# Rotary exchange of halves by ScalarE copies instead of TensorE products, in a two-layer hybrid decoder

## The chip, the cores and the metric

The kernel runs on one core of one Trainium2 chip. The metric is the device time of one execution in microseconds (us), given as the median of several runs. The engines are called PE or TensorE (matrix products), DVE or VectorE, ACT or ScalarE, POOL or GpSimd, and SP (the queue that issues the weight loads).

## What is computed

Two decoder layers over 256 tokens of 2048 features, in f32. The first layer mixes with a gated delta rule and a recurrent unit, the second with sliding-window attention; each layer then attends to 256 memory tokens and applies a gated MLP. The change touches the second layer's attention alone: 32 query heads and 8 key heads of 64 features, each normed, scaled by a gain and rotated by its position:

```python
def apply_rope(x, cos, sin):
    x1, x2 = jnp.split(xf, 2, axis=-1)           # 32 and 32 of a head's 64 features
    c, s = cos[:, :, None, :], sin[:, :, None, :]
    return jnp.concatenate([x1 * c - x2 * s, x2 * c + x1 * s], axis=-1)
...
    q = apply_rope(rmsnorm(q.reshape(bsz, s, SWA_HEADS, SWA_HD), q_norm), cos, sin)
    k = apply_rope(rmsnorm(k.reshape(bsz, s, SWA_KV_HEADS, SWA_HD), k_norm), cos, sin)
...
    sc = einsum(q, k over two blocks of 128 keys) * (SWA_HD ** -0.5), masked to a band of 128
    p  = softmax with one learned sink per head
```

The rotation needs, beside x itself, x with the two halves of a head exchanged and one of them negated.

## The kernel before

Weights are streamed in pieces of 512 rows by 256 columns. SP loads a piece to `w_raw` (four buffers), ScalarE rounds it to a high part `w_hi` (line 574), VectorE subtracts to get the low part `w_lo` (line 1029), and TensorE multiplies both with the activations, 24 products of 256 columns in a piece (lines 1720 to 1722). ScalarE and VectorE split three pieces ahead (AHEAD). Four pieces make a group of 256 output columns, that is 256 features by 256 tokens, kept as 128 partitions by 2 by 256: two heads of 64 lie on the partitions, and two such pairs side by side.

Each engine has its own program, written out in the order of a loop over the piece number t. At every t it handles its piece and then its share of the side work in a function `swa_side(t)`, so an instruction runs when those written ahead of it on its engine have run and its semaphores stand. ScalarE and VectorE each do the split of piece t + 3 first.

In the key and value stage (16 pieces) groups 0 and 1 are keys. A key group is evacuated to `norm_raw` by VectorE (line 1039), squared by ScalarE (662), its squares summed per head by TensorE (2000), and normed and gained by VectorE with n_out as the signal. TensorE then multiplied `norm_raw` with a 128x128 constant of ones and minus ones ("rot", line 2220), VectorE combined the result with sine and cosine (1586 to 1588) into `kT`, and TensorE exchanged the two key heads of a partition pair by another constant ("swap", line 2324), which ScalarE copied to `kT_swapped` (1003). The value groups that follow use the same `norm_raw` and are turned by TensorE (1702).

In the query stage (32 pieces, eight groups, the last side work reaching into the output projection) group g runs at t = 4g+3 and on: VectorE evacuates it and ScalarE squares it at t = 4g+3. At t = 4g+4 TensorE multiplies `norm_raw` with a constant that holds exchange, sign, gain and scale (`q_rotm`, line 2244) and sums the squares (2251), ScalarE takes logarithm and exponential for the norm (982, 983), and VectorE, behind its split, does the three rotary operations (1636 to 1638) into `q_rot`. At t = 4g+5 TensorE waits for `q_rot`, writes the band mask (2260 to 2262) and the scores (2270) to PSUM, VectorE takes maxima (1601 to 1604), ScalarE the exponentials (968). VectorE divides by the sums at t = 4g+6 and, ahead of its split, at t = 4g+7 (1614). At t = 4g+8 TensorE turns the probabilities in the middle of a piece (1702), ScalarE copies them out (957), and at t = 4g+10 TensorE multiplies them with the values (2284 to 2286).

Of the kernel before, what the change touches and what calls it, by code (L numbers as in the profile page):

```python
# [26 lines left out]
ALU = mybir.AluOpType  # L27
# [3 lines left out]
P = 128  # L31
TOK = 256
# [11 lines left out]
SWA_HD = 64  # L44
# [58 lines left out]
def constants():  # L103
# [21 lines left out]
    put("swap", row == (col + 64) % P)  # L125
    rot = np.zeros((P, P))
    for m in range(P):
        if m % 64 < 32:
            rot[m + 32, m] = -1.0
        else:  # L130
            rot[m - 32, m] = 1.0
    put("rot", rot)

# [41 lines left out]
def trunk(nc, a, out):  # L175
    ctx = ExitStack()
    with ctx:
# [82 lines left out]
        with s2:  # L260
# [34 lines left out]
            q_cos, q_rotm = ang[:, 0, :], ang[:, 1, 0:P]  # L295
# [85 lines left out]
        rot_done, kT_done, ksw_done, ksw_ready = sem("rot_done"), sem("kT_ready"), sem("k_swap_done"), sem("k_swap_ready")  # L381
# [177 lines left out]
        def _(act):  # L559
# [381 lines left out]

            def swa_rope(ni, g, t):

                if t == 3:
                    head_square(ni, g, nraw[:], nsq[:])
                if t == 4:
                    head_rstd(ni, B[0][:], nr[:], SWA_HD)

            def swa_side(t):
# [24 lines left out]
                if g < 8 and t == 4 * g + 3:  # L974
                    swa_rope(N_ROPE + 2 + g, GROUP[SWQ] + g, 3)
                g = (t - 4) // 4
# [15 lines left out]
            for t in range(16):  # L992
# [6 lines left out]
                if t in (4, 8):  # L999
                    swa_rope(N_ROPE + g - 1, 0, 4)  # L1000
                if t in (8, 12):
                    act.wait_ge(ksw_done, g - 1)
                    nc.scalar.copy(kTs[:, 2 * (g - 2):2 * g - 2, :], B[2][:].rearrange("p (k c) -> p k c", k=2)).then_inc(ksw_ready, 1)
# [15 lines left out]
        def _(dve):  # L1019
# [548 lines left out]
            def rope(t, ni, gi, n, dst, gain, sem_out):  # L1568
# [14 lines left out]
                if t == 7:  # L1583
                    dve.wait_ge(rot_done, r + 1)
                    dve.wait_ge(trig_ready, 2)
                    v.tensor_tensor(two(nsq[:]), two(B[1][:]), sinb[:].unsqueeze(1).to_broadcast([P, 2, TOK]), ALU.mult)
                    link(v.tensor_tensor(two(nraw[:]), two(nraw[:]), cosb[:].unsqueeze(1).to_broadcast([P, 2, TOK]), ALU.mult))
                    v.tensor_tensor(dst, two(nraw[:]), two(nsq[:]), ALU.add).then_inc(sem_out, 1)
# [34 lines left out]
            def swa_side(t):  # L1623
# [7 lines left out]
                if t >= 4 and g < 8 and t == 4 * g + 4:  # L1631
                    ni = N_ROPE + 2 + g
                    dve.wait_ge(rot_done, g + 3)
                    if g:
                        dve.wait_ge(s_done, g)
                    v.tensor_tensor(two(nr[:]), two(B[1][:]), sinb[:].unsqueeze(1).to_broadcast([P, 2, TOK]), ALU.mult)
# [23 lines left out]
            for t in range(16):  # L1660
# [10 lines left out]
                if t == 13:  # L1671
# [3 lines left out]
                    v.tensor_scalar(q_rotm, c_("rot"), gain, SWA_HD ** -0.5, ALU.mult, ALU.mult)  # L1675
# [19 lines left out]
        def _(pe):  # L1695
# [392 lines left out]
            def common(layer):  # L2088
# [10 lines left out]
                def mixout(t, between=None):  # L2099
# [3 lines left out]
                    if third and q == 0:  # L2103
                        pe.wait_ge(q_rot, 8)
# [110 lines left out]
            def rope(t, ni):  # L2215
                if t == 4:
                    head_ss(ni, nsq, B[0], c_("half"))
                if t == 7:
                    pe.wait_ge(n_out, ni + 1)
                    mm(B[1][:], c_("rot"), nraw[:], start=True, stop=True).then_inc(rot_done, 1)  # L2220
# [13 lines left out]
            def swa_side(t):  # L2234
                g = (t - 4) // 4
                if t >= 4 and g < 8 and t == 4 * g + 4:
                    ni = N_ROPE + 2 + g
                    pe.wait_ge(group_evac, GROUP[SWQ] + g + 1)
                    if g:
                        pe.wait_ge(q_rot, g)  # L2240
                    else:
                        pe.wait_ge(q_tables, 1)
                        pe.wait_ge(sv_ready, 2)
                    mm(B[1][:], q_rotm, nraw[:], start=True, stop=True).then_inc(rot_done, 1)
# [64 lines left out]
            for t in range(16):  # L2309
# [8 lines left out]
                if t in (7, 11):  # L2318
                    rope(7, N_ROPE + g - 1)
                if t in (8, 12):  # L2320
                    pe.wait_ge(kT_done, g - 1)
                    if g == 3:
                        pe.wait_ge(ksw_ready, 1)
                    mm(B[2][:], c_("swap"), kTt[:, 2 * (g - 2):2 * g - 2, :], start=True, stop=True).then_inc(ksw_done, 1)
# [29 lines left out]
```

## Time and profile before

| | |
|---|---|
| median of 3 runs | 2558.13 us (2555.41 to 2571.73) |
| span of the profiled execution | 2569.1 us |
| PE busy | 2537.0 us, 99% |
| PE weight load busy | 2289.2 us, 89% |
| DVE busy | 1762.8 us, 69% |
| ACT busy | 1139.6 us, 44% |
| POOL busy | 50.0 us, 2% |
| chain of work that ended last | PE 93%, DVE 4%, ACT 1%, issue 1% |
| granted TensorE clock, mean | 0.997 |

A row of a timeline gives the start in us from the span's start, how long the instruction (or a run of equal ones, "x2") lasted, engine, line of the program, operation, and output and inputs. Instructions of one engine overlap at their ends, so the start of the next one tells when an engine gives way. A matrix product of plain f32 operands shows as two instructions.

### The profile page before, as it was taken

What the parts mean: (1) busy time and instruction counts of PE and PEld (TensorE: products, weight loads), DVE (VectorE), ACT (ScalarE), POOL (GpSimd) and SP (SyncE); (2) the same over time, 40 slices, a digit from 0 to 9 for tenths busy, and PEclk for the clock granted to TensorE, in tenths of its full rate; (3) what the DMA queues carried; (4) which work ended last, traced back from release to release, by engine and by line L of the source; (5) the groups of instructions that cost most, each with busy time, mean ns of one, the idle gap of its engine ahead of it and who ended that gap; (6) DMA issues with size and microseconds to landing.
All of it is one profiled execution on the core that took longest, in us unless ns stands there. A gap on an engine that the chain in (4) does not pass through costs nothing.

```text
span 2569.1 us, 44977 instructions
## 1 busy us (share of the span) xinstructions
PE 2537.0 (99%) x17587; PEld 2289.2 (89%) x17587; DVE 1762.8 (69%) x2501; ACT 1139.6 (44%) x1515; POOL 50.0 (2%) x58
## 2 busy tenths in 40 slices
PE   8999999999999999999999999999999999999999
PEld 7999999999988888888888899998888888888888
DVE  6676667666777756775678767776777567765774
ACT  5444554345444434443444445544444334433443
POOL 2000000010000000000000000010000000000000
PEclk9999999999999999999999999999999999999999
DMA  7444444555456655656566543353555655655654
GB/s 216 126 121 128 124 123 132 159 181 170 150 178 191 190 192 181 196 186 194 176 196 187 179 146 107 124 181 124 171 178 182 196 186 182 188 188 174 194 188 148
DMA packets 428441, 432.38 MB, mean 168 GB/s; under 512 B 13802, under 2 KB 425747, under 8 KB 428304
## 3 DMA queue, kind: packets, MB, share of 16 engines
q1 hardware_dynamic: 423776, 422.46, 52.9%
q0 software_dynamic: 2304, 5.85, 0.8%
q8 instruction: 101, 1.65, 0.3%
q10 hardware_dynamic: 2224, 2.11, 0.3%
q14 instruction: 36, 0.29, 0.0%
HBM read 428.27 MB, written 2.10 MB: 168 GB/s over the span
## 4 chain that ended last, share of the span: by engine, by line
PE 93%; DVE 4%; ACT 1%; issue 1%; DMA 0%; SPq 0%; DVEq 0%; ACTq 0%
PE stream L1735 38%; PE stream L1736 19%; PE stream L1720 9%; PE stream L1722 9%; PE stream L1721 9%; PE bank L1839 1%; PE bank L1702 1%; DVE w_lo L1029 1%; ACT w_hi L574 1%; DVE lru_x L1084 0%; PE stream L1943 0%; PE bank L1904 0%; DVE q_buf L1084 0%; PE bank L2270 0%; PE bank L1768 0%
## 5 line engine op out<-in xcount | busy, mean ns | idle before, releaser
L1029 DVE TENSOR_TENSOR w_lo<-w_raw,w_hi 128x1024 fp32r<-128x1024 f32 x800 | 963.7, 1222 | 489.8 <-ACT w_hi L574 486.5
L574 ACT CAST w_hi<-w_raw 128x1024 fp32r<-128x1024 f32 x800 | 836.3, 1049 | 760.6 <-PE stream L1736 606.9
L1735 PE MATMUL stream<-h,w_hi 128*128 128x512 f32 x2816 | 986.2, 396 | 0.0
L1736 PE MATMUL stream<-h,w_lo 128*128 128x256 f32 x2816 | 785.5, 279 | 0.0
L1735 PEld LDWEIGHTS stream<-h,w_hi 128*128 128x128 f32 x2816 | 528.6, 188 | 127.3
L1736 PEld LDWEIGHTS stream<-h,w_lo 128*128 128x128 f32 x2816 | 530.3, 188 | 0.1
L1735 PE MATMUL stream<-act,w_hi 128*128 128x512 f32 x1408 | 494.0, 396 | 0.0
L1720 PE MATMUL stream<-h,w_hi 128*128 128x256 f32 x1536 | 457.8, 298 | 1.8 <-DVE w_lo L1029 1.8
L1722 PE MATMUL stream<-h,w_lo 128*128 128x256 f32 x1536 | 437.9, 285 | 0.0
L1721 PE MATMUL stream<-h,w_hi 128*128 128x256 f32 x1536 | 437.8, 285 | 0.0
L1736 PE MATMUL stream<-act,w_lo 128*128 128x256 f32 x1408 | 392.8, 279 | 0.0
L1735 PEld LDWEIGHTS stream<-act,w_hi 128*128 128x128 f32 x1408 | 264.3, 188 | 63.3
L1720 PEld LDWEIGHTS stream<-h,w_hi 128*128 128x128 f32 x1536 | 297.7, 194 | 16.1 <-issue 11.4
L1721 PEld LDWEIGHTS stream<-h,w_hi 128*128 128x128 f32 x1536 | 297.9, 194 | 4.0 <-issue 3.6
L1722 PEld LDWEIGHTS stream<-h,w_lo 128*128 128x128 f32 x1536 | 297.6, 194 | 0.0
L1736 PEld LDWEIGHTS stream<-act,w_lo 128*128 128x128 f32 x1408 | 265.2, 188 | 0.0
L1720 PE MATMUL stream<-act,w_hi 128*128 128x256 f32 x592 | 170.3, 288 | 0.0
L1722 PE MATMUL stream<-act,w_lo 128*128 128x256 f32 x592 | 167.6, 283 | 0.0
L1721 PE MATMUL stream<-act,w_hi 128*128 128x256 f32 x592 | 167.5, 283 | 0.0
L1449 DVE TENSOR_TENSOR ffn_cross<-stream,ffn_cross 128x512 f32<-128x512 f32 x88 | 60.9, 692 | 97.8 <-ACT ffn_cross L911 97.8
L911 ACT COPY ffn_cross<-stream 128x512 f32<-128x512 f32 x88 | 51.7, 587 | 154.0 <-PE stream L1736 154.0
L1720 PEld LDWEIGHTS stream<-act,w_hi 128*128 128x128 f32 x592 | 113.6, 192 | 0.8 <-issue 0.5
(425 smaller groups left out, 2010.3 us busy)
## 6 DMA issues: line engine op xcount, KB each, us to landing
w_raw<-in_ffn_in_w SPq DMA_DIRECT2D x352, 512.0 KB, 4.5
w_raw<-in_ffn_out_w SPq DMA_DIRECT2D x176, 512.0 KB, 3.5
w_raw<-in_hyb_in_w SPq DMA_DIRECT2D x96, 512.0 KB, 3.9
w_raw<-in_swa_in_w SPq DMA_DIRECT2D x48, 512.0 KB, 3.5
w_raw<-in_xkv_w SPq DMA_DIRECT2D x32, 512.0 KB, 3.5
w_raw<-in_hyb_out_w SPq DMA_DIRECT2D x32, 512.0 KB, 4.3
w_raw<-in_swa_out_w SPq DMA_DIRECT2D x32, 512.0 KB, 3.6
w_raw<-in_xq_w SPq DMA_DIRECT2D x16, 512.0 KB, 4.0
```

The lines of the kernel that those rows point to most:

```text
L574: nc.scalar.copy(whi[:, k], raw[:, n % NRAW]).then_inc(hi_split, 1)
L911: nc.scalar.copy(two(frt[:, t // 4]), wide(g0 + t // 4)[:, :, TOK:512]).then_inc(ffn_right, 1)
L1029: v.tensor_tensor(wlo[:, k], raw[:, n % NRAW], whi[:, k].bitcast(F32), ALU.subtract).then_inc(lo_split, 1)
L1449: v.tensor_tensor(two(frt[:, t // 4]), both[:, :, 0:TOK], two(frt[:, t // 4]), ALU.add).then_inc(group_evac, 1)
L1702: return nc.tensor.transpose(o, i, ident)
L1720: mm(o, whi[:, k, kk, w], src[:, kt, 0, :], start=first, stop=False, skip_group_check=True)
L1721: mm(o, whi[:, k, kk, w], src[:, kt, 1, :], start=False, stop=False, skip_group_check=True)
L1722: last = mm(o, wlo[:, k, kk, w], src[:, kt, 0, :], start=False, stop=final, skip_group_check=True)
L1735: mm(bank[:, m, :], whi[:, k, kk, w], src[:, kt, :, :], start=(q == 0 and kk == 0), stop=False, skip_group_check=True)
L1736: last = mm(bank[:, m, 0:TOK], wlo[:, k, kk, w], src[:, kt, 0, :], start=False, stop=(q == last_q and kk == len(kts) - 1), skip_group_chec ...
L1839: last = mm(bank[rows, o + u * CHUNK:o + u * CHUNK + CHUNK], lhs[rows, s], rhs[rows, s], start=True, stop=True)
```

## The change

The constants "rot" and "swap" and the three kinds of products that read them or `q_rotm` go, with their waits on TensorE. ScalarE writes the exchanged and signed halves of `norm_raw` to `norm_r` in four activations of 32 partitions by 512 columns (`half_turn`): for keys at t = 6 and 10 of the key stage, after the norm, and for queries at t = 4g+3, right behind the square. The swapped key heads are two copies of 64 partitions. The gain of the queries, which stood in `q_rotm`, goes into a second sine table `q_sin`, for which four copies of one column turn the gain. VectorE's first rotary operation reads `norm_r` instead of PSUM.

```diff
+            def half_turn(dst, src, done):
+                for to, sign in ((0, -1.0), (32, 1.0), (64, -1.0), (96, 1.0)):
+                    fro = to + (32 if sign < 0 else -32)
+                    last = f(dst[to:to + 32], src[fro:fro + 32], ACT.Copy, scale=sign)
+                last.then_inc(done, 1)
...
             def swa_rope(ni, g, t):
                 if t == 3:
                     head_square(ni, g, nraw[:], nsq[:])
+                if t == 6:
+                    act.wait_ge(n_out, ni + 1)
+                    half_turn(nr, nraw, halves_turned)
...
                 if g < 8 and t == 4 * g + 3:
                     swa_rope(N_ROPE + 2 + g, GROUP[SWQ] + g, 3)
+                    if g:
+                        act.wait_ge(q_rot, g)
+                    half_turn(nr, nraw, halves_turned)
...
+                if t in (6, 10):
+                    swa_rope(N_ROPE + g - 1, 0, 6)
                 if t in (8, 12):
-                    act.wait_ge(ksw_done, g - 1)
-                    nc.scalar.copy(kTs[:, 2 * (g - 2):2 * g - 2, :], B[2][:].rearrange("p (k c) -> p k c", k=2)).then_inc(ksw_ready, 1)
+                    act.wait_ge(kT_done, g - 1)
+                    for to, fro in ((0, 64), (64, 0)):
+                        last = nc.scalar.copy(kTs[to:to + 64, 2 * (g - 2):2 * g - 2, :], kTt[fro:fro + 64, 2 * (g - 2):2 * g - 2, :])
+                    last.then_inc(ksw_ready, 1)
+                if t == 12:
+                    for to, fro in ((0, 32), (32, 0), (64, 96), (96, 64)):
+                        last = nc.scalar.copy(q_gain_turned[to:to + 32], pcol("swa_q_norm", 0)[fro:fro + 32])
+                    last.then_inc(gain_turned, 1)
...
-                    dve.wait_ge(rot_done, g + 3)
+                    dve.wait_ge(halves_turned, g + 3)
                     if g:
                         dve.wait_ge(s_done, g)
-                    v.tensor_tensor(two(nr[:]), two(B[1][:]), sinb[:].unsqueeze(1).to_broadcast([P, 2, TOK]), ALU.mult)
+                    v.tensor_tensor(two(nr[:]), two(nr[:]), q_sin.unsqueeze(1).to_broadcast([P, 2, TOK]), ALU.mult)
...
-                    v.tensor_scalar(q_rotm, c_("rot"), gain, SWA_HD ** -0.5, ALU.mult, ALU.mult)
+                    dve.wait_ge(gain_turned, 1)
+                    v.tensor_scalar(q_sin, sinb[:], q_gain_turned, SWA_HD ** -0.5, ALU.mult, ALU.mult)
...
-                if t == 7:
-                    pe.wait_ge(n_out, ni + 1)
-                    mm(B[1][:], c_("rot"), nraw[:], start=True, stop=True).then_inc(rot_done, 1)
...
-                    pe.wait_ge(group_evac, GROUP[SWQ] + g + 1)
-                    if g:
-                        pe.wait_ge(q_rot, g)
-                    else:
-                        pe.wait_ge(q_tables, 1)
+                    if g == 0:
                         pe.wait_ge(sv_ready, 2)
-                    mm(B[1][:], q_rotm, nraw[:], start=True, stop=True).then_inc(rot_done, 1)
...
-                if t in (7, 11):
-                    rope(7, N_ROPE + g - 1)
-                if t in (8, 12):
-                    pe.wait_ge(kT_done, g - 1)
-                    if g == 3:
-                        pe.wait_ge(ksw_ready, 1)
-                    mm(B[2][:], c_("swap"), kTt[:, 2 * (g - 2):2 * g - 2, :], start=True, stop=True).then_inc(ksw_done, 1)
```

On ScalarE, around t = 4g+3 and 4g+4 of a query group, this stood in a row before (`w_hi` is the split of a weight piece, `norm_sq` the square of the query group, `probsT` the copies of the turned probabilities, `log1p` the logarithm and exponential of the norm):

```order
L970 ACTIVATE softmax_small<-softmax_small 128x4
L574 CAST w_hi<-w_raw 128x1024
L662 ACTIVATE norm_sq<-norm_raw 128x512
L574 CAST w_hi<-w_raw 128x1024
L957 COPY probsT<-bank 128x512 x2
L957 COPY probsT<-stream 128x512
L982 ACTIVATE log1p<-bank,bias_consts 128x8
L983 ACTIVATE log1p<-log1p 128x8
```

And now (line numbers are those of the changed kernel):

```order
L972 ACTIVATE softmax_small<-softmax_small 128x4
L566 CAST w_hi<-w_raw 128x1024
L654 ACTIVATE norm_sq<-norm_raw 128x512
L938 ACTIVATE norm_r<-norm_raw 32x512 x4
L566 CAST w_hi<-w_raw 128x1024
L959 COPY probsT<-bank 128x512 x2
L959 COPY probsT<-stream 128x512
L987 ACTIVATE log1p<-bank,bias_consts 128x8
L988 ACTIVATE log1p<-log1p 128x8
```

The four activations of `half_turn` (line 938) came in between the square and the next split; the order of the rest is the same.

On ScalarE in the key stage, from the split at t = 4 to the second pair of key copies, this stood before:

```order
L574 CAST w_hi<-w_raw 128x1024
L669 ACTIVATE norm_r<-bank,bias_consts 128x512
L670 ACTIVATE norm_r<-norm_r 128x512
L574 CAST w_hi<-w_raw 128x1024 x3
L662 ACTIVATE norm_sq<-norm_raw 128x512
L574 CAST w_hi<-w_raw 128x1024
L669 ACTIVATE norm_r<-bank,bias_consts 128x512
L670 ACTIVATE norm_r<-norm_r 128x512
L1003 COPY kT_swapped<-bank 128x512
L574 CAST w_hi<-w_raw 128x1024 x4
L1003 COPY kT_swapped<-bank 128x512
```

And now, from the two splits at t = 5 and 6:

```order
L566 CAST w_hi<-w_raw 128x1024 x2
L938 ACTIVATE norm_r<-norm_raw 32x512 x4
L566 CAST w_hi<-w_raw 128x1024
L654 ACTIVATE norm_sq<-norm_raw 128x512
L566 CAST w_hi<-w_raw 128x1024
L661 ACTIVATE norm_r<-bank,bias_consts 128x512
L662 ACTIVATE norm_r<-norm_r 128x512
L1011 COPY kT_swapped<-kT 64x512 x2
L566 CAST w_hi<-w_raw 128x1024 x2
L938 ACTIVATE norm_r<-norm_raw 32x512 x4
L566 CAST w_hi<-w_raw 128x1024 x2
L1011 COPY kT_swapped<-kT 64x512 x2
```

The half turns stand ahead of the splits of t = 7 and t = 11, and each key copy became two.

On TensorE at t = 4g+4 of a query group this stood before:

```order
L1722 MATMUL stream<-h,w_lo 128x256
L2244 MATMUL bank<-norm_raw,angle 128x512
L2251 MATMUL bank<-cst,norm_sq 128x2 x4
L1720 MATMUL stream<-h,w_hi 128x256
L1721 MATMUL stream<-h,w_hi 128x256
```

And now:

```order
L1736 MATMUL stream<-h,w_lo 128x256
L2255 MATMUL bank<-cst,norm_sq 128x2 x4
L1734 MATMUL stream<-h,w_hi 128x256
L1735 MATMUL stream<-h,w_hi 128x256
L1736 MATMUL stream<-h,w_lo 128x256
```

The exchange product is gone and the sums of squares follow the piece directly. VectorE's order is the same in both, its split ahead of the three rotary operations.

## Rows read from the trace of the kernel before

**Rows 1.** Stretch table, query stage: stretch, length, busy us per engine, clock, DMA share, GB/s.
```profile
core 0: us, PE busy (x) PEld busy (x) DVE busy (x) ACT busy (x) POOL busy (x), PEclk, DMA share, GB/s
1620.00:1640.00 20.00, 20.00 (x172) 18.47 (x172) 15.49 (x32) 11.62 (x34) 0.00 (x0) 1.00 0.35 108
```
**Rows 2.** Timeline of TensorE, one query group.
```profile
1625.57 1.02 PE L2244 MATMUL bank<-norm_raw,angle 128*128 128x512 f32 x2
1626.43 0.95 PE L2251 MATMUL bank<-cst,norm_sq 128*128 128x2 f32 x8
...
1630.19 0.40 PE L2260 MATMUL bank<-act 128*128 128x512 f32 x1
```
**Rows 3.** Timeline of VectorE, the same group and the start of the next.
```profile
1622.42 1.22 DVE L1029 TENSOR_TENSOR w_lo<-w_raw,w_hi 128x1024 fp32r<-128x1024 f32 x1
1623.56 0.69 DVE L1039 TENSOR_TENSOR norm_raw<-stream,rstd 128x512 f32<-128x512 f32 x1
...
1625.88 1.23 DVE L1029 TENSOR_TENSOR w_lo<-w_raw,w_hi 128x1024 fp32r<-128x1024 f32 x1 [0.31 <-ACT w_hi L574]
1627.02 0.69 DVE L1636 TENSOR_TENSOR norm_r<-bank,sin 128x512 f32<-128x512 f32 x1
...
1628.95 0.16 DVE L1043 SCALAR_TENSOR_TENSOR log1p<-bank,log1p 128x8 f32<-128x8 f32 x1
...
1641.38 1.22 DVE L1029 TENSOR_TENSOR w_lo<-w_raw,w_hi 128x1024 fp32r<-128x1024 f32 x1
```
**Rows 4.** Timeline of ScalarE, the same group.
```profile
1624.28 0.63 ACT L662 ACTIVATE norm_sq<-norm_raw 128x512 f32<-128x512 f32 x1 [2.50 <-DVE norm_raw L1039]
1624.82 1.03 ACT L574 CAST w_hi<-w_raw 128x1024 fp32r<-128x1024 f32 x1
...
1627.42 0.27 ACT L982 ACTIVATE log1p<-bank,bias_consts 128x8 f32<-128x8 f32 x1
```
**Rows 5.** Timeline of VectorE, first query group.
```profile
1511.81 1.23 DVE L1029 TENSOR_TENSOR w_lo<-w_raw,w_hi 128x1024 fp32r<-128x1024 f32 x1 [1.63 <-ACT w_hi L574]
...
1527.87 1.22 DVE L1029 TENSOR_TENSOR w_lo<-w_raw,w_hi 128x1024 fp32r<-128x1024 f32 x1
```
**Rows 6.** Timeline of TensorE, scores of the first and last group, first turned probabilities.
```profile
1516.68 0.40 PE L2260 MATMUL bank<-act 128*128 128x512 f32 x1
...
1528.01 1.09 PE L1702 MATMUL bank<-cst,scores 128*128 128x128 f32 x8 [1.48 <-DVE scores L1614]
...
1649.14 0.40 PE L2260 MATMUL bank<-act 128*128 128x512 f32 x1
```
**Rows 7.** Timeline of ScalarE, two neighbouring squares of the first layer.
```profile
54.90 0.61 ACT L690 ACTIVATE gdn_work<-k_buf 128x512 f32<-128x512 f32 x1
55.42 1.03 ACT L574 CAST w_hi<-w_raw 128x1024 fp32r<-128x1024 f32 x1
```
**Rows 8.** Groups of VectorE by shape: busy us, mean ns of one, idle before.
```profile
L1313 DVE TENSOR_TENSOR v_new<-u,bank 64x256 f32<-64x256 f32 x12 | 5.0, 418 | 11.5 <-PE bank L1926 11.4
...
L1241 DVE TENSOR_TENSOR gdn_work<-cst,gdn_work 128x256 f32<-128x256 f32 x4 | 1.7, 418 | 0.0
```
**Rows 9.** Timeline of VectorE, key stage.
```profile
1466.49 2.35 DVE L1029 TENSOR_TENSOR w_lo<-w_raw,w_hi 128x1024 fp32r<-128x1024 f32 x2
1469.67 0.69 DVE L1586 TENSOR_TENSOR norm_sq<-bank,sin 128x512 f32<-128x512 f32 x1 [0.83 <-PE bank L2220]
...
1471.72 0.69 DVE L1039 TENSOR_TENSOR norm_raw<-stream,rstd 128x512 f32<-128x512 f32 x1
...
1481.10 2.35 DVE L1029 TENSOR_TENSOR w_lo<-w_raw,w_hi 128x1024 fp32r<-128x1024 f32 x2
...
1486.71 0.69 DVE L1039 TENSOR_TENSOR norm_raw<-stream,rstd 128x512 f32<-128x512 f32 x1
```
**Rows 10.** Timeline of TensorE, key stage.
```profile
1473.18 1.10 PE L2000 MATMUL bank<-norm_sq,cst 128*128 128x512 f32 x2 [0.68 <-issue]
1474.11 1.02 PE L2324 MATMUL bank<-kT,cst 128*128 128x512 f32 x2
...
1491.06 0.60 PE L1702 MATMUL bank<-cst,norm_raw 128*128 128x128 f32 x4
```

## What I expect, and why

> **What bounds the kernel now.** I read the stretch table first, around the sliding-window attention. In a stretch of 20 us of the query stage TensorE is busy for all 20, VectorE for 15.5 and ScalarE for 11.6, at a granted clock of 1.00 [rows 1]. So TensorE is the bound, but a busy share does not say by how much. For that I read the timelines of one group of four query pieces (the groups repeat to within 0.01 us). On TensorE the removed product stands between two pieces: it starts at 1625.57 and the next work at 1626.43, so one product holds TensorE for 0.86 us [rows 2]. Then I followed what must be ready when the group's score products start (S = 1630.19 [rows 2]), and found a ring through three engines:
> - VectorE starts the low split of a weight piece (E = 1622.42) straight behind the second half of the softmax division, then evacuates the query group from 1623.56 [rows 3]. ScalarE squares that result from 1624.28 and takes up the next high split at 1624.82 [rows 4]. VectorE's low split of that piece waits for it and starts at 1625.88; the three rotary operations start at 1627.02 and the next VectorE work at 1628.95 [rows 3].
> - The rotated queries are thus there at 1628.95. The hand-over to TensorE costs about 0.14 us: in the first group VectorE is through with the division at 1527.87 [rows 5], and TensorE, which had waited 1.48 us for it, starts at 1528.01 [rows 6]. So TensorE could start at 1629.09, and starts at 1630.19: a slack of 1.10 us.
> - From S on, scores, maximum, exponentials and division take until the next E at 1641.38 [rows 3], 11.19 us, and most of that is one engine waiting for another.
>
> The ring without TensorE's pieces lasts (1629.09 - 1622.42) + 11.19 = 17.86 us; TensorE's own work in a group lasts 1641.38 - 1622.42 = 18.96. So the group is bound by TensorE by only 1.10 us. Whatever is put into the ring counts in full beyond that.
>
> **Removed.** Twelve products of 0.86 us: eight for queries, two for key rotation, two for the key halves. That is 10.3 us of TensorE time, all of it on the path as long as TensorE stays the bound. VectorE's first rotary operation reads SBUF instead of PSUM; the other two read SBUF already and all three together take 1.93 us, so I put the difference at nothing.
>
> **Added, its price.** A half turn is four ScalarE activations of 32 partitions by 512 columns. The trace of before has none on fewer than 128 partitions. Two neighbouring squares of 128x512 from SBUF start at 54.90 and give way at 55.42, 0.52 us [rows 7]; the square of the query group starts at 1624.28 and gives way at 1624.82, 0.54 [rows 4]. I take 0.53 each. Does a quarter of the partitions cost less? On VectorE 64x256 takes 418 ns [rows 8], and 128x256 takes 418 too [rows 8], so columns set it there; I take the same for ScalarE. Four copies: 2.12 us. Bounds from both sides: a quarter of that, 0.53, if cost went by partitions; 4 x 1.03 = 4.1, the price of the 1024-column cast [rows 4], if moving between partitions ran at half speed.
>
> The Trainium skill, page "ScalarE: Activation LUTs", section "What ACT_TABLE_LOAD costs", gives an activation with immediate operands as 186 ns plus 0.833 ns a column, with 93 ns of overlap between neighbours, and no partitions in it. By that an estimate is 0.52 us for one and 2.08 for four, which would move the sum below by 0.4 us; it also speaks against the rival of cheap copies. No row of before shows it on 32 partitions.
>
> **Query groups.** In the new order the four copies stand on ScalarE between the square and the high split. Behind them queue that split, then the copies of the turned probabilities; VectorE's low split waits for the high split, and the rotary operations stand behind the low split although their own input is ready earlier. So the copies enter the ring in full. New ring: 17.86 + 2.12 = 19.98 us, against 18.96 - 0.86 = 18.10 of TensorE work. TensorE, ready for the scores 0.86 us earlier, waits about 1.9 us for the rotated queries in every group, and the group gets 1.02 us longer. What hides the removed products then is this wait; they give nothing here.
> - First group: the low split starts at 1511.81 [rows 5]; with 2.12 of delay, 1.14 of split (1625.88 to 1627.02), 1.93 of rotary work and 0.14 the scores start at 1517.14 instead of 1516.68 [rows 6]: +0.46.
> - Seven more groups: 7 x 19.98 = 139.86 us to the last scores, where before they stand at 1649.14 [rows 6], 132.46 behind the first: +7.40.
> - Together +7.86 us. After the last scores both kernels have the same work and nothing returns the delay.
>
> The copies of probabilities are through at 1627.42 before [rows 4] and 2.12 later now, 1629.54; the scores start at 1631.21 (1629.09 + 2.12) and do not wait for them. The copy's own wait, for the previous group's rotated queries, is met long before.
>
> **Key stage.** Four products go: -3.44 us if nothing waits. What is late next: the half turn waits for the normed keys (1466.49 [rows 9]) and runs to 1468.67; the high split of a piece is behind it (1.06, from 1624.82 to 1625.88), then the low split (1.14), then rotary work (1469.67 to 1471.72, 2.05 [rows 9]), then the evacuation of the second key group at 1472.92 instead of 1471.72 [rows 9]. The head sum on TensorE waits for its square: before it starts at 1473.18 after a wait, 1.46 behind the evacuation [rows 10]; now at 1474.38. It lasts 0.93, to 1474.11 [rows 10]; there the key-half product of 0.86 falls away. TensorE's pieces go on at 1475.31, where before it was 1474.97: +0.34. The five pieces up to the value transposes last 14.37 us (1491.06 [rows 10] less 1474.97, less two products of 0.86), so they end at 1489.68. By then the second half turn decides: normed keys at 1481.10 [rows 9] plus 1.20 plus 0.53 (two key copies of 64 partitions in place of one), so 1482.83; copies, splits and rotary work as above bring the next evacuation to 1489.26 (1486.71 before [rows 9]) and the value transposes to 1490.01, 0.75 behind it (its 0.69 [rows 3] and the hand-over). Before they start at 1491.06 [rows 10]. The stage gains 1.05 us of its 3.44.
>
> At nothing: the four copies of the gain column and the wider sine table, in a stretch where ScalarE and VectorE wait for TensorE (at most 2.1 us, which would still be ahead of the piece that needs the split behind them); the constants are 256 columns shorter, loaded at the start.
>
> **Sum.** -1.05 + 7.86 = +6.8 us. Against the profiled span of 2569.1 that is 2575.9. That execution is 11.0 us longer than the median of the runs, 2558.13; the change adds the same time to either, so the forecast for the median is 2565.
>
> **Rivals.**
> - Cheap copies, faster than before: if cost goes by partitions or the copies overlap more, at 0.53 us for four the ring is 18.39, still above TensorE's 18.10; the groups get 0.57 shorter each, seven make -4.0, the first -0.86, the key stage near -2.9: -7.8, 2550. The limit is -10.3, 2548. It decides below 0.34 us a copy, where the sum crosses zero (the sum moves by about 9 us for each microsecond of four copies). For it: no row shows 32 partitions. Against: VectorE's equal rows [rows 8].
> - Held copies: if each copy starts only when the one ahead has ended, because source and target begin on other partitions, it costs the full 0.63 of the square [rows 4], 2.52 for four. Ring 20.38, first group +0.86, seven groups +10.2, key stage about -0.2: +10.9, 2569. The Trainium skill, page "VectorE: DVE Perf Modes", section "Two Vector instructions with no wait between them", states such a hold for VectorE when the start quadrant changes; it says nothing of ScalarE, and no row here shows it.
> - Half speed between partitions: 4 x 1.03 less overlap, about 3.7. Ring 21.56, first group +2.0, seven +18.5, key stage about +2.2: +22.7, 2581. Nothing in the trace speaks for it.
>
> **Numbers.** Chances: the forecast's mechanism at 0.50 to 0.56 us a copy, 0.55; held copies 0.2; cheap copies 0.17; half speed 0.04; something unseen 0.04. The likeliest alone is 2562 to 2568. For 8 in 10 the range takes in held copies and the nearer part of cheap ones, with 2 us for the spread of the runs: 2552 to 2573. A run of this kernel can tell about 1% (25.6 us) from no change; all mechanisms but the extremes lie within: faster by over 1% 0.01, slower by over 1% 0.03, within 0.96.
>
> **What would show it.** In the new profile: four copies of 32x512 that start 0.53 us apart; score products of neighbouring groups 19.98 us apart instead of 18.95; TensorE idle by about 1.9 us ahead of them, released by the last rotary operation; the first head sum of the second key group waiting about 2 us for its square. Wrong if the groups are 18.1 us apart, or if the wait stands ahead of the transposes of probabilities instead.

## The result, and the profile after

The changed kernel is slower. Twenty runs of each, taken together, have medians of 2569.18 us before (2552.64 to 2584.80) and 2586.89 after (2569.49 to 2604.53); the ratio is 1.0073, with a 95% interval of 1.0052 to 1.0094, so +13 to +24 us. The forecast was 2565 in a range of 2552 to 2573. The measured median lies within 1% of before, as forecast, but outside the range, and the change costs about two and a half times the +6.8 us of the sum.

The two profiled spans, 2569.1 and 2573.6 us, differ by 4.5 us only, because each layer's MLP, which the change does not touch, runs at one of two paces in an execution, and that of the second layer took 13.0 us more in the execution of before (last section). So stages are compared here, in one profile of each: **key** from the first head sum to the value transposes, **query** from there to the scores of the last group, and **to the MLP** from the first head sum to the first product of the second MLP. Together key and query lasted 190.0 us before and 207.3 after; to the MLP it is 354.8 and 372.2, +17.4, which is what the runs show.

On the page of the profile after, the engines (busy us, share of the span, instructions) and the chain that ended last; TensorE's part of the chain was 93%:

```profile
PE 2521.6 (98%) x17563; PEld 2293.4 (89%) x17563; DVE 1762.7 (68%) x2501; ACT 1166.2 (45%) x1561; POOL 50.1 (2%) x58
...
PE 88%; DVE 6%; ACT 3%; issue 2%; DMA 0%; SPq 0%; DVEq 0%; ACTq 0%
```

The stretch table of after (columns as in [rows 1]), the key stage and three stretches of the query stage:

```profile
1470.00:1480.00 10.00, 6.74 (x32) 5.54 (x32) 5.04 (x6) 4.71 (x8) 0.00 (x0) 0.70 0.39 130
1480.00:1490.00 10.00, 10.00 (x82) 10.00 (x81) 6.50 (x8) 6.37 (x8) 0.00 (x0) 0.96 0.35 109
...
1560.00:1580.00 20.00, 18.98 (x153) 17.60 (x154) 13.21 (x28) 11.78 (x30) 0.00 (x0) 0.91 0.34 106
1600.00:1620.00 20.00, 17.70 (x143) 15.92 (x142) 14.39 (x29) 10.90 (x30) 0.00 (x0) 0.91 0.34 105
1620.00:1640.00 20.00, 17.70 (x155) 16.44 (x155) 14.55 (x29) 12.44 (x32) 0.00 (x0) 1.00 0.32 95
```

Two things are new. TensorE stands still for 2.3 of 20 us in the query stage, as foreseen (the same stretch was full before, [rows 1]); and its clock is below 1.00 in both stages, which was not foreseen at all.

One query group of after, ScalarE's timeline, and then the group of all forty copies (mean ns of one behind the busy time):

```profile
1638.41 0.63 ACT L654 ACTIVATE norm_sq<-norm_raw 128x512 f32<-128x512 f32 x1 [2.50 <-DVE norm_raw L1052]
1639.07 2.55 ACT L938 ACTIVATE norm_r<-norm_raw 32x512 f32<-32x512 f32 x4
1641.64 1.05 ACT L566 CAST w_hi<-w_raw 128x1024 fp32r<-128x1024 f32 x1
```
```profile
L938 ACT ACTIVATE norm_r<-norm_raw 32x512 f32<-32x512 f32 x40 | 25.2, 629 | 5.1 <-DVE norm_raw L1595 4.6
```

From the square to the high split it takes 3.23 us, where it took 0.54 [rows 4]: the four copies cost 2.69 us, 0.64 each and 0.12 more for the square, which now holds the first copy for 0.66 us. VectorE and TensorE behind it:

```profile
1642.72 1.22 DVE L1042 TENSOR_TENSOR w_lo<-w_raw,w_hi 128x1024 fp32r<-128x1024 f32 x1 [3.02 <-ACT w_hi L566]
1643.87 0.68 DVE L1649 TENSOR_TENSOR norm_r<-norm_r,angle 128x512 f32<-128x512 f32 x1
...
1645.80 0.16 DVE L1056 SCALAR_TENSOR_TENSOR log1p<-bank,log1p 128x8 f32<-128x8 f32 x1
```
```profile
1645.93 0.50 PE L2264 MATMUL bank<-act 128*128 128x512 f32 x1 [2.30 <-DVE q_rot L1651]
...
1666.60 0.50 PE L2264 MATMUL bank<-act 128*128 128x512 f32 x1 [2.30 <-DVE q_rot L1651]
```

This is the ring of the prediction, link by link: the low split waits 3.02 us for the high split where it waited 0.31 [rows 3], the rotary operations start straight behind it, and the scores wait 2.30 us for the last of them. The scores of the eight groups start at 1519.69, 1540.35, 1561.02, 1582.38, 1603.04, 1625.27, 1645.93 and 1666.60: five of the seven distances are 20.66 or 20.67, and two are 21.36 and 22.23, in the stretches with a clock of 0.91.

The key stage of after, ScalarE, VectorE and TensorE:

```profile
1466.74 2.55 ACT L938 ACTIVATE norm_r<-norm_raw 32x512 f32<-32x512 f32 x4 [2.45 <-DVE norm_raw L1595]
1469.31 1.05 ACT L566 CAST w_hi<-w_raw 128x1024 fp32r<-128x1024 f32 x1
```
```profile
1473.58 0.69 DVE L1052 TENSOR_TENSOR norm_raw<-stream,rstd 128x512 f32<-128x512 f32 x1
```
```profile
1475.04 2.05 PE L2014 MATMUL bank<-norm_sq,cst 128*128 128x512 f32 x2 [3.26 <-issue]
...
1493.02 0.60 PE L1716 MATMUL bank<-cst,norm_raw 128*128 128x128 f32 x4
```

Counted from the first head sum, the second key group is evacuated 1.7 us later than before [rows 9]; its head sum has waited 3.26 us instead of 0.68 [rows 10], and it takes 2.05 us instead of 1.10: it runs at half clock, and so do the first products behind it. From there to the value transposes at 1493.02 TensorE does not wait once: 17.98 us from the start of the head sum.

### The profile page after: what moved, and what is told of

Its sections match the earlier page's. It is cut to its first block, busy times and chain, and to the rows that moved or that the text cites. A ratio compares the mean times of both kernels' runs of the same rounds, so it can differ in the third digit from the quotient of the medians.

```text
span 2573.6 us, 44966 instructions
## 1 busy us (share of the span) xinstructions
PE 2521.6 (98%) x17563; PEld 2293.4 (89%) x17563; DVE 1762.7 (68%) x2501; ACT 1166.2 (45%) x1561; POOL 50.1 (2%) x58
## 4 chain that ended last, share of the span: by engine, by line
PE 88%; DVE 6%; ACT 3%; issue 2%; DMA 0%; SPq 0%; DVEq 0%; ACTq 0%
PE stream L1749 37%; PE stream L1750 20%; PE stream L1734 8%; PE stream L1735 8%; PE stream L1736 8%; DVE w_lo L1042 1%; PE bank L1853 1%; ACT scores L970 1%; ACT w_hi L566 1%; PE bank L1716 1%; ACT norm_r L938 0%; DVE lru_x L1097 0%; PE stream L1957 0%; PE bank L2274 0%; DVE q_buf L1097 0%
```

## The experiments

Theory after the result: the ring is right, its copies are dearer because each is held until the one ahead has ended, and TensorE's clock falls behind some of the new waits. Rivals: what is dear is the narrow form, or the transfer between partitions; or ScalarE's added work itself is the cost, wherever it stands.

Each kernel was profiled, and before and after stand beside them. The first eight were timed once, at 2558.69 (k_only) to 2596.0 us (p_whole); because of the two paces of the MLP these single times say little, and the stages are compared. Copies: from the square's start to the high split's in a query group, less 0.54. Distance: the commonest between two neighbouring score starts. All in us.

| kernel | copies | key | query | distance | key + query |
|---|---|---|---|---|---|
| before | - | 31.93 | 158.08 | 18.95 | 190.0 |
| after | 2.69 | 33.76 | 173.58 | 20.66 | 207.3 |
| p_whole | 2.08 | 31.34 | 169.6 | 20.03 | 201.0 |
| p_fixed | 2.08 | 31.35 | 169.1 | 20.02 | 200.5 |
| p_place | 2.56 | 33.93 | 170.2 | 20.53 | 204.2 |
| p_cross | 2.33 | 33.47 | 170.0 | 20.30 | 203.5 |
| q_only | 2.69 | 31.92 | 175.15 | 20.67 | 207.1 |
| k_only | - | 33.88 | 158.08 | 18.95 | 192.0 |
| o_split | (not in ring) | 33.63 | 156.07 | 18.45 | 189.7 |
| k_late | 2.69 | 29.35 | 173.68 | 20.66 | 203.0 |
| mended2 | (not in ring) | 29.36 | 153.93 | 18.46 | 183.3 |
| mended3 | (not in ring) | 29.35 | 156.13 | 18.79 | 185.5 |

**What makes a copy dear.** Four kernels keep the four activations and their place and change only what they read and write; all four leave out the exchange, so the heads stay unrotated. In p_whole, p_fixed and p_cross the copies go to four different places (two of them in one tile, `stage`), so that none overwrites another.

```diff
-                for to, sign in ((0, -1.0), (32, 1.0), (64, -1.0), (96, 1.0)):
-                    fro = to + (32 if sign < 0 else -32)
-                    last = f(dst[to:to + 32], src[fro:fro + 32], ACT.Copy, scale=sign)
+                for to, sign in ((dst, -1.0), (spare, 1.0), (stage[:, 0], -1.0), (stage[:, 1], 1.0)):
+                    last = f(to[:], src[:], ACT.Copy, scale=sign)             # p_whole
+                    last = f(to[0:32], src[0:32], ACT.Copy, scale=sign)       # p_fixed
+                    last = f(to[0:32], src[32:64], ACT.Copy, scale=sign)      # p_cross
...
+                for to, sign in ((0, -1.0), (32, 1.0), (64, -1.0), (96, 1.0)):
+                    last = f(dst[to:to + 32], src[to:to + 32], ACT.Copy, scale=sign)   # p_place
```

> The changed kernel with its four half-turn activations taken on all 128 partitions, 512 columns, without any exchange, each to another tile (so the heads are not rotated). In the changed kernel the square starts 3.23 us ahead of the next split. If the copies are dear because they change partitions from one instruction to the next (held), these four start 0.53 apart and the square stands 0.54 + 4 x 0.53 = 2.66 us ahead of the split. If each activation here costs 0.64 whatever its partitions are (the engine, not the partitions), it stays at 3.2. The ring then says how far apart the scores of neighbouring groups stand: 17.96 plus what lies between square and split beyond 0.54, so 20.1 us with held copies as the cause, 20.67 otherwise; if the ring is not what sets the distance, it stays at 20.67 in both cases.

> The changed kernel with its four half-turn activations all on partitions 0 to 31, read and written, 512 columns, each to another tile (no exchange, heads not rotated). Held by a change of partitions: nothing changes, so 0.53 apart, square to split 2.66 us, groups 20.1 us apart. Dear because 32 partitions are narrow: 0.64 apart, square to split 3.2, groups 20.67. Dear because source and target differ: 0.53 apart as in the first.

> The changed kernel with its four half-turn activations each on its own 32 partitions, source and target the same (no exchange, only the signs, heads not rotated). Held by a change of partitions from one instruction to the next: 0.64 apart, square to split near 3.2 us (the first starts where the square does and is not held, so 3.1), groups about 20.6 us apart. Dear only because source and target differ: 0.53 apart, 2.66, 20.1. Dear because narrow: 0.64, 3.2, 20.67.

> The changed kernel with its four half-turn activations all from partitions 32 to 63 to partitions 0 to 31, each to another tile (heads not rotated). Held by a change of partitions from one instruction to the next: the first is held behind the square and the split behind the last, the three between start 0.53 apart, square to split about 2.9 us, groups about 20.3 us apart. Dear because source and target differ: 0.64 apart, 3.2, 20.67.

ScalarE's timelines of p_whole, p_fixed, p_cross and p_place, one query group each:

```profile
1666.63 0.63 ACT L655 ACTIVATE norm_sq<-norm_raw 128x512 f32<-128x512 f32 x1 [2.50 <-DVE norm_raw L1052]
1667.17 0.61 ACT L938 ACTIVATE norm_r<-norm_raw 128x512 f32<-128x512 f32 x1
1667.69 0.62 ACT L938 ACTIVATE spare<-norm_raw 128x512 f32<-128x512 f32 x1
1668.21 1.13 ACT L938 ACTIVATE stage<-norm_raw 128x512 f32<-128x512 f32 x2
1669.25 1.03 ACT L567 CAST w_hi<-w_raw 128x1024 fp32r<-128x1024 f32 x1
```
```profile
1667.24 0.61 ACT L938 ACTIVATE norm_r<-norm_raw 32x512 f32<-32x512 f32 x1
1667.76 0.61 ACT L938 ACTIVATE spare<-norm_raw 32x512 f32<-32x512 f32 x1
```
```profile
1666.90 0.63 ACT L655 ACTIVATE norm_sq<-norm_raw 128x512 f32<-128x512 f32 x1 [2.50 <-DVE norm_raw L1052]
1667.56 0.63 ACT L938 ACTIVATE norm_r<-norm_raw 32x512 f32<-32x512 f32 x1
1668.10 0.61 ACT L938 ACTIVATE spare<-norm_raw 32x512 f32<-32x512 f32 x1
1668.62 1.13 ACT L938 ACTIVATE stage<-norm_raw 32x512 f32<-32x512 f32 x2
1669.77 1.05 ACT L567 CAST w_hi<-w_raw 128x1024 fp32r<-128x1024 f32 x1
```
```profile
1655.94 0.63 ACT L654 ACTIVATE norm_sq<-norm_raw 128x512 f32<-128x512 f32 x1 [2.50 <-DVE norm_raw L1051]
1656.48 2.53 ACT L937 ACTIVATE norm_r<-norm_raw 32x512 f32<-32x512 f32 x4
1659.04 1.05 ACT L566 CAST w_hi<-w_raw 128x1024 fp32r<-128x1024 f32 x1
```

On one place the copies start 0.52 us apart, on 32 partitions as on 128, which is the 0.53 of the prediction: width is no cause. In p_cross every copy goes from partitions 32 to 63 to partitions 0 to 31, and only the two ends are held: the first copy, which begins to read elsewhere than the square ahead of it (0.66 us), and the split behind the last copy, which reads from partition 0 again (the last two copies take 1.15 us up to it, in p_whole 1.04). Between them the copies start 0.54 and 0.52 us apart. So a transfer between partitions is no cause either. In p_place nothing crosses, but each copy starts on other partitions than the one ahead, and the four take 2.56 us. That copies write one tile, as in after and p_place, is no cause: in p_whole two of them write `stage` and start 0.52 us apart, and both holds of p_cross stand between instructions that write different tiles. What costs is the change of the starting partition from one activation to the next. In p_cross it is that of the input alone, in after and p_place that of input and output; a change of the output's alone stands in no run. The Trainium skill, page "VectorE: DVE Perf Modes", section "Two Vector instructions with no wait between them", says of VectorE that an instruction which starts in another group of 32 partitions than the last one begins only when all earlier ones have ended; these rows show the same on ScalarE, 0.63 to 0.66 us from start to start instead of 0.52.

The ring is borne out by all five prices: 17.86 us plus the copies plus 0.10 (below) gives 20.65, 20.04, 20.04, 20.52 and 20.29 for after, p_whole, p_fixed, p_place and p_cross; measured are 20.66, 20.03, 20.02, 20.53 and 20.30.

**Each half of the change alone.** In q_only (first diff) the key stage is as before the change, with its four products; in k_only (second) the query stage is, with its eight.

```diff
-                    act.wait_ge(n_out, ni + 1)
-                    half_turn(nr, nraw, halves_turned)
...
+                    mm(B[1][:], c_("rot"), nraw[:], start=True, stop=True).then_inc(rot_done, 1)
...
+                    mm(B[2][:], c_("swap"), kTt[:, 2 * (g - 2):2 * g - 2, :], start=True, stop=True).then_inc(ksw_done, 1)
```
```diff
-                    half_turn(nr, nraw, halves_turned)
...
+                    mm(B[1][:], q_rotm, nraw[:], start=True, stop=True).then_inc(rot_done, 1)
```

> Only the queries are exchanged by ScalarE copies; key rotation and key halves go by TensorE products as before. If the loss is the ring of the query stage, the key stage (first head sum to value transposes) goes back to the 31.93 us of before, and the last group's scores still stand some 14 to 16 us later behind the value transposes than before (158.08): groups 20.67 us apart, some of them 21 to 22 where the clock falls. Rival: the two parts act on each other (the key stage's delay or its fall of the clock carries over); then the query stage would be clearly shorter than in the changed kernel (173.58).

> Only the keys are exchanged by ScalarE copies; queries go by TensorE products as before. If the parts are independent: key stage 33.8 us as in the changed kernel (31.93 before), with TensorE idle for 3.3 us ahead of the second group's head sum and the clock at its lower level behind it; query stage 158.1 as before, groups 18.95 us apart. In all about +1.8 us.

q_only has the key stage of before (31.92) and the slow query stage; k_only has the slow key stage (33.88) and the query stage of before, to 0.01 us. So each half costs by itself, +17.1 and +1.95, and the two are independent. Their sum, 19.0, is above the 17.3 of both together, because q_only shows distances of 22.24, 21.35 and 22.21 in its query stage and after only two such: 3.8 us of falls of the clock against 2.3. The third fall is also why its +17.1 lies above the 14 to 16 us that were expected.

**The ring opened.** If the copies cost because they stand in the ring, it suffices to let the high split of the piece that VectorE waits for go ahead of them:

```diff
-                if t < 5 or t % 4 != 2:
+                if (t < 5 or t % 4 != 2) and not (t % 4 == 0 and t):
                     split(SWQ + t + AHEAD)
+                if t % 4 == 3 and t < 31:
+                    split(SWQ + t + 1 + AHEAD)
```

> The changed kernel with one ScalarE instruction moved: the high split of t = 4g+4 runs ahead of the square and the half turn (at t = 4g+3) instead of behind them, in a stretch where ScalarE waits for the evacuation. If the ring is the cause, the split (1.06) and the low split behind it (1.14) drop out of it: VectorE's low split to evacuation to square (1.86 and 0.66), copies 2.57, rotary work and hand-over 2.13, 11.19 from scores on: 18.4 us from group to group, against 18.95 before and 18.10 of TensorE work; TensorE waits about 0.3 us a group and the clock stays up. Key stage unchanged at 33.8. If instead the copies themselves are what TensorE waits for wherever the split stands, or the split was not on the path, groups stay near 20.67.

The timelines of VectorE and TensorE of o_split show it:

```profile
1619.42 0.69 DVE L1651 TENSOR_TENSOR norm_r<-norm_r,angle 128x512 f32<-128x512 f32 x1 [0.82 <-ACT norm_r L938]
1620.03 0.68 DVE L1652 TENSOR_TENSOR norm_raw<-norm_raw,angle 128x512 f32<-128x512 f32 x1
```
```profile
1603.04 0.50 PE L2266 MATMUL bank<-act 128*128 128x512 f32 x1
...
1621.49 0.50 PE L2266 MATMUL bank<-act 128*128 128x512 f32 x1
```

The groups come 18.45 apart, 0.5 below before, with the same ScalarE work. The rotary operations now wait for the copies alone (0.82 us), TensorE hardly waits at all (0.09 us ahead of a group's scores), and the clock stays at 1.00 through the query stage. The rival that ScalarE's work is the cost wherever it stands has fallen. The last distance is 20.67: there the piece belongs to the following projection, whose split the edit left where it was.

**The key stage.** In k_late the half turn of the keys stands one step later, behind the high split of that step and just ahead of the next head square, instead of ahead of the split.

```diff
-                if t in (6, 10):
-                    swa_rope(N_ROPE + g - 1, 0, 6)
+                if t in (7, 11):
+                    swa_rope(N_ROPE + g - 1, 0, 7)
```

> The changed kernel with the key half turns moved behind the high split of t = 7 and t = 11 (they stood ahead of it, at t = 6 and 10). If the key stage loses because the split waits behind the half turn and the low split, the rotary work, the evacuation and the square behind that, then the head sum of the second key group comes near 1473.2 on the clock of before (idle about 1.5 us instead of 3.3), the clock does not fall and the key stage lasts about 29.5 us instead of 33.8. If the fall of the clock has nothing to do with the idle time, it falls all the same. Query stage as in the changed kernel, groups 20.67 us apart.

TensorE's timeline and the stretch of k_late:

```profile
1487.08 1.10 PE L2014 MATMUL bank<-norm_sq,cst 128*128 128x512 f32 x2 [1.50 <-issue]
...
1502.40 0.60 PE L1716 MATMUL bank<-cst,norm_raw 128*128 128x128 f32 x4
```
```profile
1480.00:1490.00 10.00, 8.50 (x66) 7.85 (x65) 6.67 (x8) 6.77 (x10) 0.00 (x0) 1.00 0.41 127
```

The key stage takes 29.35 us, 2.58 less than before and 4.41 less than after, and the clock stays up. That is three of the four products (3 x 0.86). The second head sum comes 14.03 us behind the first, as before (14.05): the time of the first rotation product has become wait, 1.50 us instead of 0.68.

How much of after's 33.76 is the clock? The second head sum and the value transposes of p_whole, and those of p_cross:

```profile
1487.85 1.10 PE L2014 MATMUL bank<-norm_sq,cst 128*128 128x512 f32 x2 [2.76 <-issue]
...
1503.91 0.66 PE L1716 MATMUL bank<-cst,norm_raw 128*128 128x128 f32 x4 [0.58 <-DVE norm_raw L1052]
```
```profile
1486.02 2.05 PE L2014 MATMUL bank<-norm_sq,cst 128*128 128x512 f32 x2 [2.90 <-issue]
...
1504.07 0.60 PE L1716 MATMUL bank<-cst,norm_raw 128*128 128x128 f32 x4
```

Up to the second head sum the two differ by 0.14 us only (15.28 and 15.42 us behind the first). From it to the transposes p_whole takes 16.06 us, 0.58 of them a wait for the second evacuation, and p_cross, with the clock down, 18.05 without any wait. The same products take 15.32 us without a wait and at a clock of 1.00 in k_late, and 17.98 in after. So the fall of the clock takes 2.66 us of TensorE's time in after. Not all of it is added to the stage, since a wait as in p_whole falls away: p_cross is 2.73 us above k_late in this part, but 1.99 above p_whole. All five kernels of the table whose second head sum waited 2.9 to 3.3 us (after, p_place, p_cross, k_only, o_split) show the 2.05; in the other seven, with waits of 0.68 to 2.77, it is 1.10.

**A kernel with both orders.** mended2 joins the two, and takes the last group's split along. mended3 adds a third edit, the rotary operations ahead of the low split on VectorE.

```diff
+                if t % 4 == 3:
+                    split(SWQ + t + 1 + AHEAD)
...
-                        mixout(t - 32, t != 34)
+                        mixout(t - 32, t not in (32, 34))
```

> Both changes of order in one kernel: in the query stage ScalarE's high split of a group's second piece stands ahead of the square and the half turn, now for the last group too (there the piece is the first of the following projection), and in the key stage the half turns stand one step later, behind the high split and ahead of the head square. Theory (held copies on a ring through three engines, plus TensorE's clock falling behind its idle time): key stage 29.35 us as in k_late, value transposes to first scores 24.8 and groups 18.45 apart as in o_split, the last one too (it was 20.67 there): first head sum to last scores 29.35 + 24.8 + 7 x 18.45 = 183.3 us against 190.0 before, 6.7 us less, and no fall of the clock in either stage. Rival (ScalarE's added work is itself the cost, wherever it stands): groups stay near 20.66 and the kernel is slower than before by some 13 us.

> mended2, and on VectorE the three rotary operations of a query group stand ahead of the low split that was in front of them (1.14 us). Theory: the ring of 18.45 us loses 1.14 us and falls below TensorE's own work of a group, 18.95 - 0.86 = 18.09 us, so that the groups come 18.1 apart and TensorE waits for nothing: 29.35 + 24.5 + 7 x 18.1 = 180.5 us, 9.5 less than before. Rival (the low split, now later by the rotary operations' 1.93 us, is what TensorE's next pieces wait for): a wait for w_lo of up to 1.9 us stands in the groups and they stay at 18.45 or above.

Scores of two neighbouring groups of mended2:

```profile
1619.71 0.50 PE L2266 MATMUL bank<-act 128*128 128x512 f32 x1
...
1638.17 0.50 PE L2266 MATMUL bank<-act 128*128 128x512 f32 x1
```

mended2 does what the theory says: key 29.36, groups 18.46 apart to the last, 183.3 us in all, 6.7 less than before and 24 less than after, no fall of the clock in either stage. Of this 5.0 us reach the second MLP (349.8 us to it, 354.8 before), since the clock fell once later, in the attention to the memory tokens, where both kernels have the same work (0.91 in that stretch). The runs: median 2563.93 us against 2569.60 of before beside it, ratio 0.9977 with an interval of 0.9943 to 1.0012, so a gain is not proven by the times; the profile shows one, in the stages that were edited.

mended3 was expected at 18.1 and came out at 18.79 (ratio 0.9994, 0.9960 to 1.0027); the named rival is wrong too, since nothing waits for `w_lo`. Its VectorE rows:

```profile
1619.42 0.69 DVE L1642 TENSOR_TENSOR norm_r<-norm_r,angle 128x512 f32<-128x512 f32 x1 [1.95 <-ACT norm_r L938]
```

In mended2 the rotary operations already waited 0.82 us for the copies; the 1.14 us of low split ahead of them lay inside that wait and were in no ring. Moved behind them, it stands ahead of the softmax's first maximum, which starts 2.94 us after the scores instead of 2.60; the ring grows by these 0.34 us, 18.45 to 18.79. The wait could have been read from o_split's row above.

## Why the prediction was wrong

**The ring: right.** That the copies enter the ring in full, behind them the high split, the low split and the rotary operations; that TensorE then waits, and that the removed products give nothing: the rows of after show each link, and o_split that taking the copies out of it is enough. The 17.86 us held for five prices of the copies.

**The price of the copies: the first failed term.** 0.53 each was taken from neighbours that all start on partition 0; that columns and not partitions set the price was right (p_fixed). But copies that each start elsewhere are held, 2.69 us in place of 2.12. The rival of held copies named the cause and was given 0.2; its own price, 2.52, lacked the square, which holds the first copy. The 0.57 us come eight times: 4.6 us. The row that would have told, activations on changing partitions, was not in the trace of before, and the rule for VectorE was the nearest thing to it: the half turn changes its starting partitions in every instruction, so the rival deserved more than 0.2.

**The first product after a wait: not in the sum.** Before, the second mask product of a group starts 0.23 us behind the first; after, behind the wait, it is 0.33 to 0.34 in every group. It stands in each of the seven distances: 0.7 us.

**TensorE's clock: the second failed term, put at nothing without a reason.** In the query stage of after two distances are 0.70 and 1.57 us above the others, 2.3 us. In the key stage the head sum and the products behind it run at the lower of the two clock levels (1.2 instead of 2.4 GHz): 17.98 us to the transposes against 15.32 in k_late, 2.66 us, of which 2.35 go beyond the forecast (below). The prediction priced the new waits as time lost and not what TensorE does behind them. The Trainium skill, page "TensorE: Matmul & The Clock Gate", section "HAM oscillation — how this bites in real kernels", describes such a return to the half rate behind waits between groups of products; the key stage agrees (a granted clock of 0.70 in the 10 us that hold the wait of 3.26 us and the head sum behind it). In the query stage it is less plain: p_place with 20.53 us a group shows no fall, p_whole with 20.03, and so shorter waits, shows three. What decides when the clock falls was not settled.

**Key stage: wrong sign.** Forecast -1.05, measured +1.83, so 2.88 us lie between. The second head sum starts 15.78 us behind the first, where the forecast had 15.25 (1474.38 less the first head sum's 1459.13): the held copies of the first half turn, 0.53. From there to the value transposes it takes 17.98 us, where the forecast had 15.63: 2.35, and as TensorE waits for nothing there, they are the clock; its 2.66 also fill the wait of 0.33 that the forecast left ahead of the transposes. The second half turn, which was to decide, is held as well, but the slowed TensorE no longer waits for what hangs on it. Without a fall p_whole, at very nearly the forecast price, gained 0.59, not 1.05, for the most part because the two key copies of 64 partitions start elsewhere each and are held too (1.27 us where one took 0.46; the sum had 0.53 more, not 0.81).

That the head sum would wait longer was said, with about 2 us where 3.26 came. By the prediction's own terms it was 2.74: 0.68 as before, 1.20 for the later square, and 0.86 because the first rotation product no longer stands ahead of the wait; this last was left out, and p_whole waits 2.76. The held copies add the other 0.5. Two steps of the key sum also carry 0.06 and 0.08 us that its text does not explain (1466.49 to 1468.67 for copies of 2.12, and 0.75 for 0.69 and a hand-over of 0.14); they decide nothing.

**The sum.** +6.8 forecast; 4.6 (held copies) + 0.7 (first products) + 2.3 (clock, query stage) + 2.9 (key stage) make +17.3, which is the measured 207.34 - 190.01. By cause, the 10.5 us beyond the forecast are held copies 5.1, the clock 4.6 and first products 0.7.

**The level.** 2565 also rested on a median of three runs, 2558.13; that of twenty is 2569.18. The forecast is 21.9 us below the measured median: 11.0 are this, 10.9 the size of the change. The prediction put 2 us down for the spread of the runs, though the three runs it had lay 16 us apart and the span of the profiled execution was 11 above their median. That was to be read. Either miss alone would have put the time outside the range of 2552 to 2573: 2569.2 with +6.8 is 2576, and 2558.1 with the measured 17.7 is 2575.8.

## What to carry to other kernels

Before work is moved to an engine that is half idle, follow the ring of waits around its new place: a product on a busy engine may cost 0.86 us, and its replacement three times that if a split that others wait for stands behind it. Then put what others wait for ahead of the new work; in the query stage here the same copies cost nothing as soon as one cast went first. And a wait of TensorE is not priced at its length alone: look whether the clock fell behind it.

## What the runs showed of the hardware

- ScalarE's activations of 512 columns overlap at their ends by some 0.1 us (0.52 us apart, 0.61 long) while they start on the same partitions, and not where the starting partition changes (0.63 to 0.66 apart, 0.63 long); 32 partitions cost what 128 cost.
- The MLP's wide products have two paces, each for a whole layer of an execution, at a granted clock of 1.00 in both. One group of them from 1900 to 2300 us, in the second layer, before and after (instructions, busy us, mean ns of one; the counts also differ because the window cuts the layer at another place):

```profile
L1735 PE MATMUL stream<-h,w_hi 128*128 128x512 f32 x782 | 276.4, 399 | 0.0
```
```profile
L1749 PE MATMUL stream<-h,w_hi 128*128 128x512 f32 x828 | 287.1, 391 | 0.0
```

  From the first wide product of the second layer to the end it is 755.15 us in the profile of before and 742.1 in those of after, q_only, k_only and o_split; in the first layer, from its first wide product to the head sum, 748.46 in before and after, and 762.54 in o_split, k_late, mended2 and mended3. Each layer adds 12 to 14 us or does not, whatever the kernel (k_only shows neither, p_whole both), and the twenty times of each kernel fall into groups about that far apart, as they would if the paces were their cause: before 2552.6 to 2559.2, 2568.6 to 2573.5, 2582.3 to 2584.8; after 2569.5 to 2576.4, 2585.6 to 2590.9, 2601.9 to 2604.5. What chooses the pace was not found; that all three groups moved by 17 to 20 us is the plainest measure of the change.
